# Nine score visits a phase instead of eleven in a hybrid attention layer, with visits and first rows at other slots

## The diff under test

The list of pieces is written out. Block 4's second piece (128 columns) is computed in the visit of block 6's second piece (384), and block 1 (256) in the visit of block 5's second piece (256); block 0 stays joined to block 2. The slots of visits go from -18, -15, -12, -9, -3, 1, 7, 9, 13, 16, 19 to -17, -13, -10, -8, -3, 1, 7, 12, 16. The first row of block 6 goes from slot -15 to -13, that of 7 from -9 to -8, that of 4 from 9 to 8, that of 3 from 13 to 12; blocks 5, 2, 0 and 1 keep theirs. Block 4 now ends with its first piece, so its waits, its place in the work buffer (128 columns more) and the columns for its row minima change with it; two constants of one column each become one tensor.

```diff
--- before.py
+++ after.py
@@ -94,7 +94,7 @@
 
 PAIRS = (6, 7, 5, 4, 3, 2, 0, 1)
 ROWS = [(h, n) for n in PAIRS for h in range(2)]
-PIECES = [(n, c) for n in PAIRS for c in range(n // 4 + 1)]
+PIECES = [(6, 0), (6, 1), (4, 1), (7, 0), (7, 1), (5, 0), (5, 1), (1, 0), (4, 0), (3, 0), (2, 0), (0, 0)]
 NPIECES = 2 * len(PIECES)
 STEPS = [(h, g, c) for g in (3, 2, 1, 0) for h in range(2) for c in range(g + 1)]
 NROWS, NSTEPS = len(ROWS), len(STEPS)
@@ -109,12 +109,15 @@
 _at = 0
 for _h, _n in ((0, 6), (0, 7), (1, 6), (1, 7), (0, 3), (0, 2), (1, 3), (1, 2), (0, 1), (0, 0), (1, 1), (1, 0), (1, 5), (1, 4), (0, 5)):
     ROW_OFF[_h, _n] = _at
-    _at += P * (_n + 1)
+    _at += P * (_n + 1 + ((_h, _n) == (0, 6)))
 WORK_LEN = _at
-ROW_OFF[0, 4] = ROW_OFF[0, 6]
-FREE_AT = {(h, n): (-1, STEP_END[(h, n // 2)]) for h, n in ROWS}
-FREE_AT[0, 4] = (0, STEP_END[(0, 3)])
-FREE_AT[0, 6] = (-1, STEP_END[(0, 2)])
+
+ROW_OFF[0, 4] = ROW_OFF[0, 6] + 3 * P
+FIRST_C = {n: 1 if n == 4 else 0 for n in PAIRS}
+LAST_C = {n: 0 if n == 4 else n // 4 for n in PAIRS}
+FREE_AT = {(h, n, FIRST_C[n]): (-1, STEP_END[(h, n // 2)]) for h, n in ROWS}
+FREE_AT[0, 4, 0] = (0, STEP_END[(0, 3)])
+FREE_AT[0, 6, 0] = (-1, STEP_END[(0, 2)])
 K_LOADS, V_LOADS = (16, 8), (17, 9)
 
 STORED = (64 + 192 + 16, 64 + 16 + 32)
@@ -123,11 +126,13 @@
 
 NS = 2 * NSTEPS
 HIGH_AT = {14 + 2 * e: e for e in range(8)}
-PIECE_SLOT = [-18, -15, -12, -9, -3, 1, 7, 9, 13, 16, 16, 19]
-JOINED = PIECES.index((0, 0))
+PIECE_SLOT = [-17, -13, -13, -10, -8, -3, 1, 1, 7, 12, 16, 16]
+JOINED = [p for p in range(1, len(PIECES)) if PIECE_SLOT[p] == PIECE_SLOT[p - 1]]
 LEAD_FROM = NS + PIECE_SLOT[0]
-ROW_LATER = {0: 3, 1: 2}
-ROW_SLOT = [PIECE_SLOT[PIECES.index((n, n // 4))] + 2 * h + ROW_LATER.get(n, 0) for h, n in ROWS]
+ROW_AT = {6: -13, 7: -8, 5: 1, 4: 8, 3: 12, 2: 16, 0: 19, 1: 21}
+ROW_SLOT = [ROW_AT[n] + 2 * h for h, n in ROWS]
+
+LOW_AT = {1: 22, 4: 18}
 
 
 def pieces_at(s):
@@ -148,7 +153,7 @@
 
 def piece_start(p):
 
-    return piece_columns(JOINED - 1) if p == JOINED else 0
+    return piece_columns(p - 1) if p in JOINED else 0
 
 
 def step_columns(k):
@@ -171,7 +176,7 @@
 
     cost = 0
     for _, p in pieces_at(s):
-        cost += 3 * piece_columns(p) + (0 if p == JOINED else 300)
+        cost += 3 * piece_columns(p) + (0 if p in JOINED else 300)
     if not first:
         if s % 2 == 0:
             cost += 260 * (step_columns(s // 2) // P)
@@ -265,8 +270,8 @@
         ident, head_mean = (consts[:, n, :] for n in range(2))
         bias_all = sb("bias_all", [P, 8])
         norm_w = sb("norm_w", [P, 8])
-        eps_c = sb("eps_c", [P, 1])
-        one_c = sb("one_c", [P, 1])
+        fixed = sb("fixed", [P, 2])
+        eps_c, one_c = (fixed[:, n:n + 1] for n in range(2))
         pages = sb("pages", [1, 16], I32)
         small = sb("small", [P, 24])
         s_mask = sb("s_mask", [P, DS + 2])
@@ -456,6 +461,18 @@
             h, n = ROWS[r]
             return work[:, ROW_OFF[h, n]:ROW_OFF[h, n] + P * (n + 1)]
 
+        def low_of(r):
+
+            h, n = ROWS[r]
+            at = LOW_AT[n] + h if n in LOW_AT else 4 + r % 4
+            return small[:, at:at + 1]
+
+        def other_of(r):
+
+            h, n = ROWS[r]
+            at = 16 + h if n == 4 else r % 4
+            return small[:, at:at + 1]
+
         def turn_bank(name, item, odd):
 
 
@@ -820,7 +837,7 @@
                 n, c = PIECES[p]
                 if p == 0:
                     pe.wait_ge(big_free, NBIG * a + 6)
-                if not (before(a, 1) and p == 0) and p != JOINED:
+                if not (before(a, 1) and p == 0) and p not in JOINED:
                     pe.wait_ge(copied, NPIECES * a + 2 * p)
                 cols, at = piece_columns(p), piece_start(p)
                 qq, kk = slice(P * n, P * n + P), slice(512 * c, 512 * c + cols)
@@ -1188,11 +1205,11 @@
 
                 row, n = row_tile(r), P * (ROWS[r][1] + 1)
                 h, m = ROWS[r]
-                act.wait_ge(copied, NPIECES * (phase_of(kind, i) - 1) + 2 * PIECES.index((m, m // 4)) + h + 1)
+                act.wait_ge(copied, NPIECES * (phase_of(kind, i) - 1) + 2 * PIECES.index((m, LAST_C[m])) + h + 1)
                 if kind == "dl":
                     if m <= 1:
                         act.wait_ge(probable[1], NROWS * i + r - 3)
-                    av(row, row, ACT.Exp, scale=-1.0, bias=small[:, 4 + r % 4:5 + r % 4],
+                    av(row, row, ACT.Exp, scale=-1.0, bias=low_of(r),
                        accum_out=small[:, 8 + r % 4:9 + r % 4]).then_inc(dl_exp, 1)
                     return
                 tmp = sums[:, r % 2, 0:n]
@@ -1492,8 +1509,8 @@
                 dve.wait_ge(fold_hi, 4 * (ph - 1) + which + 1)
                 ve.tensor_tensor(rows, o_bank[HD * h:HD * h + HD, which % 2, :], rows, ALU.add).then_inc(folded, 1)
 
-            ve.memset(one_c[:], 1.0)
-            ve.memset(eps_c[:], EPS).then_inc(consts_set, 1)
+            ve.memset(one_c, 1.0)
+            ve.memset(eps_c, EPS).then_inc(consts_set, 1)
             ve.memset(warm.bitcast(F32), 0.0)
             ve.memset(ones, 1.0).then_inc(warm_set, 1)
             dve.wait_ge(pre_set, 1)
@@ -1545,10 +1562,10 @@
                         dve.wait_ge(table_in[h], 16 * i + 16)
                 for h in range(2):
                     r = ROWS.index((h, n))
-                    when, step = FREE_AT[h, n]
-                    if c == 0 and not (before(a, 1) and when < 0):
+                    when, step = FREE_AT.get((h, n, c), (None, None))
+                    if when is not None and not (before(a, 1) and when < 0):
                         dve.wait_ge(turned, NSTEPS * (a + when) + step)
-                    dve.wait_ge(scored, NPIECES * a + 2 * (p + (p == JOINED - 1)) + h + 1)
+                    dve.wait_ge(scored, NPIECES * a + 2 * (p + (p + 1 in JOINED)) + h + 1)
                     bank = sc_bank[:, h, piece_start(p):piece_start(p) + cols]
                     row = row_tile(r)[:, 512 * c:512 * c + cols]
                     if kind == "sb":
@@ -1560,18 +1577,18 @@
                         ins.then_inc(copied, 1)
                         continue
                     hold(dve, "dve")
-                    if p >= JOINED:
+                    if n == 0:
                         dve.wait_ge(dl_exp, NROWS * i + r - 3)
-                    low = small[:, 4 + r % 4:5 + r % 4] if c == 0 else small[:, r % 4:r % 4 + 1]
+                    low = low_of(r) if c == 0 else other_of(r)
                     at = 1024 - P * (n + 1) + 512 * c
                     ins = ve.tensor_tensor_reduce(out=row, in0=bank, in1=tables[:, h, at:at + cols],
                                                   scale=1.0, scalar=3.0 * FAR, op0=ALU.add, op1=ALU.min, accum_out=low)
-                    ins.then_inc(row_min if c == 1 else copied, 1)
-                if kind == "dl" and c == 1:
+                    ins.then_inc(row_min if n >= 4 and c == LAST_C[n] else copied, 1)
+                if kind == "dl" and n >= 4 and c == LAST_C[n]:
                     for h in range(2):
                         r = ROWS.index((h, n))
                         dve.wait_ge(row_min, 8 * i + r + 1)
-                        ve.tensor_tensor(small[:, 4 + r % 4:5 + r % 4], small[:, 4 + r % 4:5 + r % 4], small[:, r % 4:r % 4 + 1], ALU.min)\
+                        ve.tensor_tensor(low_of(r), low_of(r), other_of(r), ALU.min)\
                             .then_inc(copied, 1)
 
             def running_sum(kind, i, r):
```

## The computation

```python
def stick_breaking(q, k, v, q_pos, bias):
    z = jnp.einsum('bqhd,bshd->bhqs', q, k, preferred_element_type=F32) * (HEAD_DIM ** -0.5)
    z = z + bias.astype(F32)[None, :, None, None]
    s_pos = jnp.arange(k.shape[1])
    mask = s_pos[None, :] < q_pos[:, None]
    log_keep = jnp.where(mask, jax.nn.log_sigmoid(-z), 0.0)
    later = jnp.concatenate([log_keep[..., 1:], jnp.zeros_like(log_keep[..., :1])], axis=-1)
    log_remain = lax.cumsum(later, axis=3, reverse=True)
    a = jnp.where(mask, jnp.exp(jax.nn.log_sigmoid(z) + log_remain), 0.0)
    return jnp.einsum('bhqs,bshd->bqhd', a.astype(v.dtype), v, preferred_element_type=F32)

def prompt_layer(x, slopes, pre_w, w_in, sb_b, sb_w, dl_w, w_out, post_w):
    h = rmsnorm(x, pre_w)
    q_sb, k_sb, v_sb, g_sb, q_dl, k_dl, v_dl, g_dl = in_projection(h, w_in)
    o_sb = stick_breaking_prompt(q_sb, k_sb, v_sb, sb_b)
    res = [dilated_prompt(q_dl, k_dl, v_dl, slopes, w, r) for (w, r) in DILATIONS]
    o_dl = combine_by_denominator([a for a, _ in res], [c for _, c in res])
    m = mix_out(o_sb, g_sb, o_dl, g_dl, sb_w, dl_w, w_out)
    return x + rmsnorm(m, post_w).astype(x.dtype)
    ...
```

## Baseline

| what | value |
|---|---|
| median of 3 runs | 845.02 us (844.65 to 845.57) |
| the profiled execution's own time | 846.25 us |
| its span in the trace | 844.4 us |
| PE (TensorE matmul) busy | 806.1 us, 95% |
| DVE (VectorE) busy | 571.6 us, 68% |
| ACT (ScalarE) busy | 466.8 us, 55% |
| POOL (GpSimd) busy | 304.5 us, 36% |
| score matmuls of one kind (L830, k_hi by q_hi) | 192, 42.5 us |

### Its profile

One profiled execution on the slowest core, in us unless ns is written; L12 is line 12 of the kernel. 1 busy time (PEld: TensorE's weight loads), 2 busy tenths in 40 slices (PEclk: granted clock), 3 DMA queues, 4 the chain that ended last, 5 costly groups with the idle time before them and its releaser, 6 DMA issues.

```text
span 844.4 us, 15337 instructions
## 1 busy us (share of the span) xinstructions
PE 806.1 (95%) x5567; PEld 706.7 (84%) x5567; DVE 571.6 (68%) x1168; ACT 466.8 (55%) x918; POOL 304.5 (36%) x250
## 2 busy tenths in 40 slices
PE   7999999999999999999999999999989688999997
PEld 5888898999978999998899999988978576777775
DVE  5657897676868877767787676768887674323433
ACT  7526665544676654446676544666666774444432
POOL 1326455221445522224554322344620453223221
PEclk9999999999999999999999999999999799999999
DMA  9231122212312221332131213221213945786621
GB/s 270 48 106 52 45 58 58 71 46 82 119 34 48 80 77 36 78 97 70 42 86 36 70 42 97 83 81 33 71 52 94 324 155 161 220 249 207 205 75 50
DMA packets 140095, 82.50 MB, mean 98 GB/s; under 512 B 44403, under 2 KB 134259, under 8 KB 139764
## 3 DMA queue, kind: packets, MB, share of 16 engines
q1 hardware_dynamic: 138356, 68.94, 28.5%
q10 hardware_dynamic: 1664, 12.58, 4.5%
HBM read 64.46 MB, written 25.43 MB: 106 GB/s over the span
## 4 chain that ended last, share of the span: by engine, by line
PE 71%; ACT 8%; issue 6%; DVE 6%; SPq 4%; DMA 2%; POOL 2%; DVEq 0%; ACTq 0%; POOLq 0%
PE proj_bank L733 13%; PE proj_bank L735 11%; PE proj_bank L734 11%; PE sc_bank L994 9%; PE sc_bank L830 6%; PE sc_bank L845 5%; PE o_bank L866 3%; PE o_bank L865 3%; SPq L603 2%; PE sc_bank L766 2%; DVE work L1582 2%; PE o_bank L928 2%; POOL work L1838 2%; PE proj_bank L872 1%; PE sc_bank L1038 1%
## 5 line engine op out<-in xcount | busy, mean ns | idle before, releaser
L733 PE MATMUL proj_bank<-h_hi,w_hi 128*128 128x384 f32 (+1 forms) x768 | 278.1, 362 | 0.9 <-DVE gated L1452 0.9
L735 PE MATMUL proj_bank<-h_hi,w_lo 128*128 128x384 f32 (+1 forms) x768 | 251.3, 327 | 0.0
L734 PE MATMUL proj_bank<-h_lo,w_hi 128*128 128x384 f32 (+1 forms) x768 | 250.9, 327 | 0.0
L733 PEld LDWEIGHTS proj_bank<-h_hi,w_hi 128*128 128x128 f32 x768 | 144.6, 188 | 25.6 <-issue 21.3
L1533 DVE TENSOR_TENSOR split<-sc_bank,split 128x512 fp32r<-128x512 f32 (+1 forms) x160 | 101.2, 632 | 85.9 <-ACT split L1185 84.9
L1185 ACT ACTIVATE split<-sc_bank 128x512 fp32r<-128x512 f32 (+1 forms) x160 | 87.6, 547 | 115.2 <-PE sc_bank L845 114.4
L1838 POOL TENSOR_TENSOR work<-work 128x896 f32<-128x896 f32 (+7 forms) x64 | 94.8, 1484 | 148.2 <-DVE work L1582 145.9
L734 PEld LDWEIGHTS proj_bank<-h_lo,w_hi 128*128 128x128 f32 x768 | 145.0, 189 | 3.6 <-issue 3.6
L735 PEld LDWEIGHTS proj_bank<-h_hi,w_lo 128*128 128x128 f32 x768 | 144.2, 188 | 0.0
L1812 POOL CAST w_hi<-w_raw 128x512 fp32r<-128x512 f32 x64 | 43.2, 675 | 179.5 <-PE proj_bank L735 89.4
L1582 DVE TENSOR_TENSOR_SCAN work<-work 128x896 f32<-128x896 f32 (+7 forms) x64 | 96.7, 1511 | 16.0 <-ACT work L1203 16.0
(11 more groups left out here) (169 smaller groups left out, 1358.2 us busy)
## 6 DMA issues: line engine op xcount, KB each, us to landing
w_raw<-in_w_in_dram SPq DMA_DIRECT2D x64, 256.0 KB, 2.8
work<-in_x_prompt_dram SPq DMA_DIRECT2D x8, 512.0 KB, 7.9
tables<-in_c_prompt_table_dram ACTq DMA_DIRECT2D x8, 512.0 KB, 4.1
out_dram<-in_cache_k_dil_dram ACTq DMA_DIRECT2D x8, 512.0 KB, 4.0
out_dram<-in_cache_v_dil_dram ACTq DMA_DIRECT2D x8, 512.0 KB, 4.4
kc<-in_cache_k_sb_dram SPq DMA_DIRECT2D x64, 64.0 KB, 1.9
vc<-in_cache_v_sb_dram SPq DMA_DIRECT2D x64, 64.0 KB
wo_raw<-in_w_out_dram SPq DMA_DIRECT2D x8, 512.0 KB, 7.3
```

The source lines that it names most:

```text
L733: mm(o, w_hi[s][:, k, :], h_hi[:, k, c0:c0 + n_all], start=(k == 0), stop=False)
L734: mm(o, w_hi[s][:, k, :], h_lo[:, k, c0:c0 + n_all], start=False, stop=False)
L735: last = mm(o, w_lo[s][:, k, :], h_hi[:, k, c0:c0 + n_all], start=False, stop=(k == NK - 1))
```

## On the chip

The edit cost 0.93% of the run time.

The changed kernel takes 853.16 us (852.17 to 854.37, 4 runs), against 845.3 us for the kernel before (844.65 to 846.77, 4 runs): a ratio of 1.0093, 95% interval 1.0079 to 1.0107. It is 8 us slower. The profiled execution took 853.59 us, its span is 851.8 us.

What follows compares the result with a forecast made beforehand. It took TensorE to bound the kernel where the change acts, its projection windows being mostly full. The terms summed as 845.0 - 2.5 - 2.5 - 0.5 + 1.0 = 840.5 us, with a range of 837.0 to 844.5.

Steps and rivals of the forecast that it cites:

- strongest way to slower: Crowded sb rows cost 2 us more in each of four sb preparations, 8 us in all: 848.5 us; slower, chance 0.10.
- joins save TensorE's time: Score visits: joining block 4's piece to block 6's saves 0.20 us, block 1 with block 5's 0.11; 2.5 us over eight phases.
- the wait behind block 4's first piece goes: Three sb phases: block 4's second piece no longer waits for VectorE to copy 512 columns; all 2.5 us counted.
- the last phase gives 0.5 us: Last phase: block 1's visit, standing 5.7 us behind VectorE, goes; TensorE runs into the next wait, so 0.5 us saved.
- crowding costs 1 us: Before slot 0 of sb phases: blocks 6 and 7 start within seven slots instead of eight, ending one later; 1 us lost.

## Afterwards

### Why the prediction was wrong

The prediction was 840.5 us, with 837.0 to 844.5; the kernel took 853.16 us. It named the mechanism that decided, crowded sb rows, as its strongest way to slower, with 848.5 us, and gave it 1 us in the sum and a chance of 0.10.

**The main cause.** Blocks 6 and 7 start two slots and one slot later before each phase, and the rows of the sb phases then reach ScalarE late. At the start of an sb phase TensorE waits up to 2.46 us for the probability of block 7's first row, 7.9 us in all, where it never waited for one before, and behind two of the three long ones its granted clock falls in the profiled execution. With nothing changed but the slots of blocks 6 and 7, and no join, the kernel took 853.4 us (two executions about 850 us, two about 856 us): a loss of 5 to 11 us. With that one probability moved ahead of a gate chunk in ScalarE's order, and all else as in the changed kernel, it took 847.3 us: 5.9 of 7.9 us come back. The row itself is ready in time: GpSimd finishes its difference at 241.46 us, TensorE runs out of work at 244.8 us (247.26 - 2.46), and ScalarE takes it at 246.16 us.

**The clock's part.** In the profiled execution of the changed kernel the granted clock was 0.69, 0.63, 0.60 and 0.64 in the windows of 4 us from 88, 248, 572 and 644 us; in the kernel before it was full in every window between 40 and 660 us. An estimate from these four windows, 4 us times the missing part of the clock, is 1.2 + 1.5 + 1.6 + 1.4 = 5.7 us, of the 12.5 us by which the changed kernel comes later to the last phase's visit of blocks 2 and 0 (672.5 - 660.0). What the waits cost at the full clock is seen where only the slots were moved: 83.3 us for a stretch that took 82.0 us before, 1.3 us more. In the changed kernel the stretch with these waits and the full clock took 82.4 us, with the joins' saving in it; with the probability ahead of the gate chunk it was 81.8 us.

**That joins save TensorE's time: right, its size too small.** The sum had 0.31 us a phase. A stretch between two visits of blocks 2 and 0 in which TensorE never waits went from 78.3 to 77.6 us, 0.7 us less; with block 1's join alone it was 77.85 us and the kernel took 843.1 us for 845.0. In the changed kernel two of the three stretches of this kind gave it back to a wait of 0.6 us (next step), and took 78.3 and 78.4 us. The price of a visit was taken from the chain's pieces, which show the visit's own matmuls and not the gaps at its edges: in the changed kernel a visit's first matmul starts 0.27 us behind the projection matmul ahead of it (411.48 to 411.75 us), and projection matmuls follow each other in 0.17 us. The Trainium skill, "TensorEngine Tiling (Array Packing)", section "Key Properties", says that a change of the tiling mode drains TensorE; each visit goes from 128 rows to 64 and back, and the 0.7 us for two visits fewer agrees with a price at the edges.

**That the wait behind block 4's first piece goes: right, and partly paid back.** The 2.5 us are gone, and three waits of the next phase's projection for VectorE (q_lo) came, 1.8 us in all.

**That the last phase gives 0.5 us: wrong in size and in reason.** From its visit of blocks 2 and 0 to the end the kernel went from 184.4 to 179.3 us, 5.1 us less. The join is not the reason: with block 1's join alone that stretch is 183.9 us (842.1 - 658.2) and ScalarE still waits 3.9 us for the output weights; with block 7's slots moved and no join it is 178.7 us and that wait is gone. What differs is the loads' lead: in the kernel before they start at 658.30 us, ScalarE is ready for the first weights at 660.23 us, 1.9 us later, and gets them at 664.87 us; with block 7's slots moved they start at 656.63 us, and ScalarE takes the first at 661.51 us, 4.9 us later, without a wait. Later rows are not needed for it: with block 7's second visit and rows one slot earlier than before, that wait is 0.17 us and the stretch 180.5 us. Why the loads get this lead was not taken apart. Ahead of it, though, the last whole stretch grew by 5.2 us (63.6 to 68.8), so the last phase as a whole gave nothing.

**That crowding costs 1 us: the step that failed.** It was priced by one slot, as if each engine moved along by itself. The later slots alone, without a join, cost 8.3 us (853.37 - 845.03), against 1 us in the sum. In the changed kernel, cut at each phase's visit of blocks 2 and 0, it was, stretch by stretch: 4.2 us up to the first cut, 2.0, 0.4 and 1.3 us in the three stretches with an sb start (each net of the saving above), and 5.2 us in the last whole one; 0.6 us were won in the others and 5.1 us at the end, so that the spans differ by 7.4 us. Of the 4.2 us, 1.3 lie ahead of the first score visit (52.6 us for 51.3) and are not the slots': with ScalarE's order changed it came at 51.3 us, at the same slot. In the rest of this stretch TensorE waits 3.0 us instead of 0.9 for VectorE to copy a gate chunk, and the clock is 0.69 behind it. In the last whole stretch TensorE is idle 5.9 us for 3.5 (68.80 - 62.91, 63.60 - 60.08) and its clock falls at 640 to 648 us, and to 0.85 at 668 to 672 us. Two things were missed. First, every engine works in a fixed order, so lateness passes from VectorE (block 6's running sum, then the copy of block 7's scores) to ScalarE, which waits 3.05 us for that copy and has five activations, 4.3 us, to do ahead of the next high part. Then it waits 5.27 us at a gate chunk with a ready row behind it. Second, waits of this size can bring the lower clock: two stretches with the same waits took 84.0 us with the granted clock down to 0.63 in a 4 us window and 82.4 us at the full clock.

**Which move does it.** Block 7's alone made the kernel faster, 841.6 us, though TensorE then waited for that probability three times 2.0 us; with block 6's on top the waits were 2.4 us, each some 10 us behind one of 1.6 us for VectorE's low part of the transposed rows, and it took 853.4 us. With all joins and block 7 moved back by a slot it took 858.8 us. Three slots between the blocks, as in the changed kernel, but with block 6 where it was, cost nothing (844.3 us). So neither the distance nor block 7's slot is the cause by itself, but block 6's rows two slots later together with block 7's. GpSimd's order, where weight splits now stand ahead of block 6's second difference, is not the main cause either: with the difference 2.9 us earlier ScalarE took the row at the same time, and the kernel took 849.9 us, with fewer drops of the clock.

**What stays open.** 2 us of the loss are left with ScalarE's order mended; the wait of 3.0 us for the gate chunk in the first sb phase is still there then. When a wait brings the lower clock and when it doesn't is open as well, and why block 7's move alone makes the stretches with an sb start shorter than before. Block 6 at its old slots with block 4's piece joined wasn't tried: block 4's place in the work buffer is not free that early.

### What to carry to other kernels

Where each engine takes its work in a fixed order, a row moved by two slots is priced by what stands behind it in the order of every engine, not by its own slack: look for the engine that waits at one item with a ready one behind it, and reckon with the lower clock behind the waits that this brings. Measure a move of slots and a saving of work in separate kernels, since here one saved 2 us, the other cost 8, and only the sum was to be seen. And don't credit a gain at the end of a kernel to a change before a run with that change alone shows it; here a load's arrival gave 5 us to a kernel with no join at all.

### What the runs showed of the hardware

A gate product of VectorE with two inputs in SBUF (L1494, 128 x 384) took 2.66 us at 239.21 us, while GpSimd's difference ran from 239.06 to 241.46 us; the same product with GpSimd idle took 0.55 us. It did so at all three like places of the changed kernel (239, 402 and 562 us), and it lies in the chain that makes ScalarE wait 5.27 us. In the kernel before the product came at 238.91 us, ahead of GpSimd's difference at 239.07 us, and took 0.53 us. The Trainium skill, "SBUF — State Buffer", section "SBUF: two separate sides", says that VectorE and GpSimd lock a shared pair of ports for a whole instruction, the later one blocking, and that a VectorE operation with two SBUF inputs is among those that take it, against a GpSimd operation that reads SBUF; the trace agrees, as the product ended 0.4 us behind the difference; and in the kernel before, where the product came first, the difference took 2.64 us instead of 2.40. A slot of order thus also decides who finds the ports taken.

The lower clock follows the idle of TensorE, but not each time: behind a wait of 2.46 us at 247 us the granted clock was 0.63 in the next window, behind one of 2.45 us at 410 us it was 1.00. Single executions of one kernel differ with it: of ten with ScalarE's order changed, the three fastest (844.6 to 845.5 us) had a mean granted clock of 0.994, the other seven (846.3 to 849.45 us) 0.989 to 0.991.
